# A decoder layer on eight cores: a reordered opening, a ring of ten weight places, and two places instead of three for the upper halves

## The chip, the cores and the metric

The kernel runs on 8 cores of one Trainium2 chip. Every core runs the same program on its own 64 prompt tokens and its own sample request of 8 tokens; no core talks to another. The metric is device time in microseconds of the slowest core; less is better.

## The reference, cut to what matters

```python
u = rmsnorm(h, norm_mix_g); z = u @ w_in
q, k, v, xr, gr = jnp.split(z, split_at, axis=-1)
attn, k_buf, v_buf = attend(q, k, v, l)          # window 128, sinks, position bias
xc, conv_new = causal_conv(xr, conv_prev, conv_w, conv_b)
hr, lru_new = rg_lru(xc, pos, lru_prev, w_gate_a, b_gate_a, w_gate_x, b_gate_x, lru_lambda)
rec = hr * jax.nn.gelu(gr)
mixed = jnp.concatenate([rmsnorm(attn, attn_out_g), rmsnorm(rec, rec_out_g)], axis=-1)
h = h + mixed @ w_out
h = h + jnp.square(jax.nn.relu(rmsnorm(h, norm_mlp_g) @ w_up)) @ w_down
y = rmsnorm(h, final_norm_g)
```

All is fp32. `D_MODEL` is 2048, the MLP is 8192 wide, the recurrent group has 1024 channels in 8 blocks of 128. The recurrence (`rg_lru`) is a linear scan over the tokens whose two gates are products of the convolved input with a 128x128 matrix per block.

## The kernel before, in words

**Slabs.** All weights (180 MB) are cut into 172 slabs of 128 partitions x 2048 fp32, which SyncE's queue loads in the order of use. A slab is split in two for TensorE: ScalarE writes its upper half with a rounding copy (`high(s)`, L740 to L746) into one of `HI_RING` = 3 places `w_hi`, and VectorE writes the rest, `w_raw - w_hi`, over the raw slab (`low(s)`, L971 to L976). A product is then three passes, w_hi with x_hi, w_hi with x_lo, w_lo with x_hi. `high(s)` waits until TensorE has finished slab s - HI_RING, since that slab held the same place:

```python
if s >= HI_RING:
    act.wait_ge(slab_used, s - HI_RING + 1)
A(w_hi[s % HI_RING][:, :], w_raw[PLACE[s]][:, :], ACT.Copy).then_inc(hi_ready, 1)
```

The raw slabs lie in `RING` = 9 places; 9 more join later, when other tiles are done (`JOINS`). A load waits until TensorE has used the slab that lay there.

**Order.** The first 28 slabs are the input projection. Slabs 0, 5, 10, 15, 18, 21, 24 and 27 (`X_SLAB`) are "branches": branch n is recurrent block n over all 536 tokens, 96 matmuls at L490 (`xr`). Between them stand four kv slabs, twice four q slabs and four times two gate (gr) slabs, at L507 (`rows`). Then come 16 slabs of the output projection (8 att, 8 rec), 64 up and 64 down. Each engine's program is written out by hand in this order, and each engine runs its own strictly in order.

**One stage.** From branch n on, the work is: `branch_out(n)` (VectorE, PSUM times the token factors `rb`), `tap0(n)` (ScalarE) and `taps(n)` (VectorE) make the convolution `xc`; `gates(n)` (TensorE, L568) follows a slab or two later and waits for it (`conv_ready`); `gate_tanhs(n)` (ScalarE), `decay(n)` (VectorE), `tau_root(n)` (ScalarE, with a table load for the square root) and `states(n)` (VectorE, the scan) run beside branch n+1. The next slabs are split in between: in the loop over n both engines take the slabs of `slabs_ahead(n)`, from X_SLAB[n] + 2 on. ScalarE runs

```python
gate_tanhs(n - 1); high(ahead.pop(0)); tau_root(n - 1); tap0(n); ...  # L861 to L879
```

and VectorE `decay(n - 1); low(ahead.pop(0)); states(n - 1); branch_out(n); taps(n)` and then the other slabs (L1167 to L1180).

**Opening.** x arrives in eight loads. ScalarE squares each of its 16 tiles (L761) and makes 9 of the 16 tiles `x_hi` (L765), VectorE makes the other 7 (L1015) and all 16 `x_lo` (L1020), GpSimd adds the squares (L952). TensorE starts branch 0 with the first tiles. The sums give one factor per token (`rb`) on all partitions, used by `branch_out`.

**End.** GpSimd also squares and adds the two normed groups (`group_sum`, L954) for their RMSNorm sums, which TensorE takes up at L660 (`mixed_sums`).

Of the kernel before, what the change touches and what calls it, by code (L numbers as in the profile page):

```python
# [17 lines left out]
F32 = mybir.dt.float32  # L18
# [6 lines left out]
P = 128  # L25
# [31 lines left out]


# [19 lines left out]
GATES_AFTER = [4, 3, 3] + [2] * (NB - 3)  # L78
# [15 lines left out]
RING, FROM_ATT, ONCE, FROM_REC = 9, 3, 4, 2  # L94
# [12 lines left out]
HI_RING = 3  # L107
# [23 lines left out]
def _places():  # L131
# [3 lines left out]
    for s in range(SLABS):  # L135
# [3 lines left out]
        else:  # L139
# [13 lines left out]
         ("hist", NB * HIST)]  # L153
# [26 lines left out]

class Steps:
# [11 lines left out]
def hymba_core(nc, weights, x_t, x_own, params, consts, rel_bias, onehot, gy_mask, key_mask, force, w_gates, cache_kt,  # L193
# [70 lines left out]
    forced = sb("forced", [LT], F32, reg_l + 5 * LB)
    rb = sb("rb", [T], F32, reg_l + 6 * LB)
    gate_w = sb("gate_w", [2, 2, P], F32, reg_l + 7 * LB)
    nx_var = sb("nx_var", [T], F32, reg_l + 4 * LB)
    nx_root = sb("nx_root", [T], F32, reg_l + 3 * LB)
    nx_a = sb("nx_a", [T], F32, reg_l + 2 * LB)


    ATT_BYTES = 4 * (NKEY * (2 * PAIRS + 1) + 2 * NKEY_S + 2 * KV * P * 3 + KV * (WINDOW + OWN) + HEADS * OWN
                     + KV * 4 * P + 2 * ROWS_S)
    ATT_BYTES = max(ATT_BYTES, FROM_ATT * SLAB * 4)
    reg_t = region(ATT_BYTES)

    assert T <= LB and ATT_BYTES >= (KT - 5) * LB
    sq = [sb(f"sq{k}", [T], F32, reg_l + k * LB if k < 5 else reg_t + (k - 5) * LB) for k in range(KT)]
# [22 lines left out]
    place_at += [reg_t + i * SLAB * 4 for i in range(FROM_ATT)] + once_at + [reg_l + i * SLAB * 4 for i in range(FROM_REC)]  # L301
# [5 lines left out]
    nrm = small("nrm", [8, 4])  # L307
# [4 lines left out]
    half_b = small("half_b", [2, NB])  # L312
    conv_out = small("conv_out", [NB, 2, HIST])
# [12 lines left out]
    hs_own = others("hs_own", [NB, OWN])  # L326
    stat = small("stat", [6, PAIRS + 1])
# [38 lines left out]
    fsum_ready, mix_sums = sem("fsum_ready"), sem("mix_sums")  # L366
# [4 lines left out]
    dve_step, pool_step = sem("dve_step"), sem("pool_step")  # L371
# [14 lines left out]
    NRM = {"prev": 0, "own": 1, "att": 2, "rec": 3, "mlp": 4, "fin": 5}  # L386
# [7 lines left out]
    def _(sp):  # L394
        x_v = x_t.rearrange("(k p) t -> p k t", p=P)
# [19 lines left out]
        sp.dma_start(par[:, :], params).then_inc(par_landed, 16)  # L415
        for i in range(KT // XG):
# [990 lines left out]
```

## Time and profile before

| | |
|---|---|
| median of 3 runs | 650.4 us (649.98 to 650.93) |
| profiled execution | 650.16 us, span of its slowest core 648.4 us |
| busy share of the span | PE 94%, DVE 84%, ACT 67%, POOL 5% |
| granted TensorE clock, mean of a core | 0.976 to 0.987 of full speed |
| DMA | 190.01 MB, mean 293 GB/s |
| chain that ended last | PE 73%, DVE 11%, DMA 7%, ACT 4% |

PE is TensorE's matmuls, DVE is VectorE, ACT is ScalarE, POOL is GpSimd, SP is SyncE, whose queue issues the loads. The span leaves out some 1.8 us around it. Matmul ends are modelled, so two starts tell more than one duration. A stage is read with the view of stretches: each row gives a stretch of time, the busy time of each engine in it with its number of instructions, TensorE's granted clock, and what the DMA engines did.

### The profile page before, as it was taken

What the parts mean: (1) busy time and instruction counts of PE and PEld (TensorE: products, weight loads), DVE (VectorE), ACT (ScalarE), POOL (GpSimd) and SP (SyncE); (2) the same over time, 40 slices, a digit from 0 to 9 for tenths busy, and PEclk for the clock granted to TensorE, in tenths of its full rate; (3) what the DMA queues carried; (4) which work ended last, traced back from release to release, by engine and by line L of the source; (5) the groups of instructions that cost most, each with busy time, mean ns of one, the idle gap of its engine ahead of it and who ended that gap; (6) DMA issues with size and microseconds to landing.
All of it is one profiled execution on the core that took longest, in us unless ns stands there. A gap on an engine that the chain in (4) does not pass through costs nothing.

```text
span 648.4 us, 7661 instructions; the slowest of 8 cores (645.4 to 648.4 us)
## 1 busy us (share of the span) xinstructions
PE 611.9 (94%) x3013; PEld 415.4 (64%) x3013; DVE 543.6 (84%) x496; ACT 436.9 (67%) x373; POOL 35.3 (5%) x23
## 2 busy tenths in 40 slices
PE   0699999999999978999999999999999999999994
PEld 0686977988798744666666666666656666666652
DVE  6999679797769899989889898898876888888774
ACT  5824686595658664877777777777756767766663
POOL 3800000000010016000000000000000000000000
PEclk9799999999999997999999999999999999999998
DMA  8959859855377979699999999999999999999991
GB/s 230 333 137 320 270 160 275 301 201 203 130 268 255 350 263 331 208 327 347 329 345 347 336 335 330 336 352 343 336 338 334 340 348 342 335 338 337 338 336 40
DMA packets 31173, 190.01 MB, mean 293 GB/s; under 512 B 3705, under 2 KB 6497, under 8 KB 9049
## 3 DMA queue, kind: packets, MB, share of 16 engines
q1 hardware_dynamic: 30190, 188.49, 86.7%
q10 hardware_dynamic: 948, 1.04, 0.6%
q8 instruction: 24, 0.39, 0.2%
q14 instruction: 11, 0.09, 0.1%
HBM read 187.96 MB, written 1.80 MB: 293 GB/s over the span
## 4 chain that ended last, share of the span: by engine, by line
PE 73%; DVE 11%; DMA 7%; ACT 4%; issue 2%; POOL 1%; POOLq 1%; SPq 0%; DVEq 0%; ACTq 0%
PE ps L507 60%; PE ps L490 8%; DMA w_raw<-weights 7%; DVE w_lo L976 4%; PE ps L568 2%; ACT w_hi L746 1%; DVE x_lo L1020 1%; POOL rec L960 1%; PE ps L600 1%; DVE xp L1086 1%; POOLq L1393 1%; DVE x_hi L1015 1%; DVE xc L1062 1%; ACT L787 1%; PE ps L695 1%
## 5 line engine op out<-in xcount | busy, mean ns | idle before, releaser
L976 DVE TENSOR_TENSOR w_lo<-w_raw,w_hi 128x2048 fp32r<-128x2048 f32 x172 | 391.7, 2288 | 55.3 <-ACT w_hi L746 54.7
L746 ACT ACTIVATE w_hi<-w_raw 128x2048 fp32r<-128x2048 f32 x172 | 327.7, 1915 | 112.0 <-PE ps L507 83.1
L507 PE MATMUL ps<-w_hi,hid_lo 128*72 128x512 f32 x256 | 101.5, 397 | 0.0
L507 PE MATMUL ps<-w_hi,hid_hi 128*72 128x512 f32 x256 | 101.2, 395 | 0.1
L507 PE MATMUL ps<-w_hi,u_hi 128*72 128x512 f32 x256 | 101.3, 396 | 0.0
L507 PE MATMUL ps<-w_hi,u_lo 128*72 128x512 f32 x256 | 100.3, 392 | 0.0
L490 PE MATMUL ps<-x_hi,w_hi 128*128 128x268 f32 x256 | 56.6, 304 | 19.7 <-ACT w_hi L746 14.6
L507 PE MATMUL ps<-w_lo,hid_hi 128*72 128x512 f32 x256 | 69.9, 395 | 0.7 <-DVE w_lo L976 0.6
L507 PE MATMUL ps<-w_lo,u_hi 128*72 128x512 f32 x256 | 69.6, 393 | 0.0
L490 PEld LDWEIGHTS ps<-x_hi,w_hi 128*128 128x128 f32 x256 | 42.3, 198 | 21.7 <-ACT w_hi L746 14.6
L490 PE MATMUL ps<-x_lo,w_hi 128*128 128x268 f32 x256 | 54.5, 296 | 0.0
L507 PEld LDWEIGHTS ps<-w_lo,hid_hi 128*72 128x72 f32 x256 | 35.8, 142 | 25.7 <-DVE w_lo L976 3.8
L507 PEld LDWEIGHTS ps<-w_hi,hid_hi 128*72 128x72 f32 x256 | 36.2, 142 | 24.6 <-issue 2.5
L507 PEld LDWEIGHTS ps<-w_hi,hid_lo 128*72 128x72 f32 x256 | 36.4, 142 | 23.0 <-issue 0.6
L507 PEld LDWEIGHTS ps<-w_lo,u_hi 128*72 128x72 f32 x256 | 36.2, 141 | 22.9
L507 PEld LDWEIGHTS ps<-w_hi,u_hi 128*72 128x72 f32 x256 | 36.2, 141 | 21.5
L507 PEld LDWEIGHTS ps<-w_hi,u_lo 128*72 128x72 f32 x256 | 36.2, 141 | 21.4
L490 PEld LDWEIGHTS ps<-x_lo,w_hi 128*128 128x128 f32 x256 | 42.2, 199 | 0.0
L507 PE MATMUL ps<-w_hi,x_hi 128*72 128x512 f32 (+1 forms) x96 | 39.4, 411 | 0.0
L507 PE MATMUL ps<-w_hi,x_lo 128*72 128x512 f32 (+1 forms) x96 | 38.5, 401 | 0.0
L490 PE MATMUL ps<-x_hi,w_lo 128*128 128x268 f32 x256 | 38.2, 293 | 0.0
L490 PEld LDWEIGHTS ps<-x_hi,w_lo 128*128 128x128 f32 x256 | 35.1, 196 | 0.0
(203 smaller groups left out, 569.1 us busy)
## 6 DMA issues: line engine op xcount, KB each, us to landing
w_raw<-weights SPq DMA_DIRECT2D x172, 1024.0 KB, 16.5
x_raw<-x_t SPq DMA_DIRECT2D x8, 536.0 KB, 12.7
gate_w<-w_gates ACTq DMA_DIRECT2D x6, 128.0 KB, 6.7
h<-x_own SPq DMA_DIRECT2D x1, 576.0 KB
gy_dram<-gy SPq DMA_DIRECT2D x1, 512.0 KB
bias_p<-gy_dram SPq DMA_DIRECT2D x8, 48.0 KB
y<-h SPq DMA_DIRECT2D x1, 324.0 KB
forced<-force SPq DMA_DIRECT2D x1, 269.5 KB, 20.1
```

Source lines behind the costliest of these rows:

```text
L490: ins = nc.tensor.matmul(ps[:, half, 0:HALF], w[:, k * P:(k + 1) * P], x[:, k, half * HALF:(half + 1) * HALF], start=k == 0 and x is x_hi ...
L507: ins = nc.tensor.matmul(ps[0:t1 - t0, bank, :], x[:, k0 + j, t0:t1], w[:, j * CB:(j + 1) * CB], start=first and j == 0 and w is wh and x ...
L568: ins = nc.tensor.matmul(ps[:, 2 + 2 * gi + c, 0:w], gate_w[:, n % 2, gi, :], xc[:, c * LH:c * LH + w], start=True, stop=True)
L600: ins = nc.tensor.transpose(ps[:, bank, j * OWN:(j + 1) * OWN], src[0:OWN, j * P:(j + 1) * P], ident[0:OWN, 0:OWN])
L695: ins = nc.tensor.matmul(ps[0:OWN, GAIN_BANKS[j], :], ones[0:1, 0:OWN], gain[0:1, j * CB:(j + 1) * CB], start=True, stop=True)
L746: A(w_hi[s % HI_RING][:, :], w_raw[PLACE[s]][:, :], ACT.Copy).then_inc(hi_ready, 1)
L787: ins = A(dst[:, c * LH:c * LH + w], ps[:, b + c, 0:w], ACT.Tanh, bias=half_b[:, gi, n:n + 1], scale=0.5)
L960: step(nc.gpsimd.tensor_tensor(t[:, 0:w, :], t[:, 0:w, :], t[:, w:2 * w, :], ALU.add))
L976: v.tensor_tensor(w_lo[p][:, :], w_raw[p][:, :], w_hi[s % HI_RING][:, :].bitcast(F32), ALU.subtract).then_inc(lo_ready, 1)
L1015: v.tensor_scalar(x_hi[:, k, :], x_raw[:, k, :], col("g_mix", k), None, ALU.mult).then_inc(xhi_dve, 1)
L1020: v.scalar_tensor_tensor(x_lo[:, k, :], x_raw[:, k, :], col("g_mix", k), x_hi[:, k, :].bitcast(F32), ALU.mult, ALU.subtract).then_inc(xlo_ ...
L1062: ins = v.scalar_tensor_tensor(xc[:, :], xp[:, j:j + LT], col("conv_w", n + j * NB), xc[:, :], ALU.mult, ALU.add)
```

## The change

- **Opening.** ScalarE makes all 16 `x_hi` and no squares at first; VectorE makes all 16 `x_lo`. Slab 0 is loaded and split in two halves, the first ahead of x. x lies in HBM so that each partition's row is one run. Slabs 3 to 9 are issued without a wait for the squares. The squares come later, in place over `x_raw`, in four ScalarE instructions of 2144 columns, and VectorE adds them. `x_raw` moves to other memory.
- **Factors by token.** The sums go to TensorE as 5 products with one column, so the reciprocal square root is taken over 5 columns with the tokens on partitions (`r_tm`). TensorE spreads them over the partitions by 5 products with a diagonal (`spread_r`), inside branch 1. ScalarE copies branch 0 out of PSUM (`raw`) meanwhile. `gates(0)` runs inside branch 1, after its third quarter, and no longer ahead of it.
- **Small masks.** The mask `forced` of 539 columns becomes 8 + 3 columns, at the only places that matter.
- **No GpSimd.** The group's squares are one ScalarE instruction (`mix_square`), and TensorE adds 8 products with one column.
- **Places.** `HI_RING` 3 to 2, `RING` 9 to 10. `slabs_ahead` and the order of `high`, `tau_root` and `tap0` in the loop stay as they were.
- **End.** The products with the last gain move from the end of each down group to three slabs of the last group.

```diff
+CHUNKS = [(0, 112), (112, 112), (224, 112), (PREV0, WINDOW), (OWN0, OWN)]
-GATES_AFTER = [4, 3, 3] + [2] * (NB - 3)
+GATES_AFTER = [0, 4, 3] + [2] * (NB - 3)
-RING, FROM_ATT, ONCE, FROM_REC = 9, 3, 4, 2
+RING, FROM_ATT, ONCE, FROM_REC = 10, 3, 4, 2
-HI_RING = 3
+HI_RING = 2
-S_START = 4
+S_START = 6
...
         sp.dma_start(par[:, :], params).then_inc(par_landed, 16)
+        sp.dma_start(w_raw[0][:, 0:half], weights[0, :, 0:half]).then_inc(first_landed, 16)
         for i in range(KT // XG):
-            sp.dma_start(x_raw[:, XG * i:XG * (i + 1), :], x_v[:, XG * i:XG * (i + 1), :]).then_inc(x_landed[i], 16)
+            sp.dma_start(x_raw[:, XG * i:XG * (i + 1), :], x_t[:, XG * i:XG * (i + 1), :]).then_inc(x_landed[i], 16)
             if i == 1:
-                slab_load(0)
+                sp.dma_start(w_raw[0][:, half:], weights[0, :, half:]).then_inc(slab_landed[0], 16)
+        slab_load(1)
+        slab_load(2)
...
+        for s in range(3, RING):
+            slab_load(s)
         sp.wait_ge(x_whole, 1)
...
@@ xr(n)
+                if n == 1 and k0 == 0:
+                    spread_r()
+                    bias_rows()
+                if n == 1 and k0 == 2 * KS:
+                    gates(0)
...
         def mixed_sums(i, bank):
-            pe.wait_ge(fsum_ready, i + 1)
-            nc.tensor.matmul(ps[0:OWN, bank, 0:1], fsum[:, i, :], ones[:, 0:1], start=True, stop=True).then_inc(mix_sums, 1)
+            pe.wait_ge(mix_squared, i + 1)
+            for k in range(NB):
+                ins = nc.tensor.matmul(ps[0:OWN, bank, 0:1], mix[i][0][:, k, :], ones[:, 0:1], start=k == 0, stop=k == NB - 1)
+            ins.then_inc(mix_sums, 1)
...
@@ ScalarE
         for k in range(KT):
             if k % XG == 0:
                 act.wait_ge(x_landed[k // XG], 16)
-            A(sq[k][:, :], x_raw[:, k, :], ACT.Square).then_inc(x_squared, 1)
-            if k not in X_DVE:
-                A(x_hi[:, k, :], x_raw[:, k, :], ACT.Copy, scale=col("g_mix", k)).then_inc(xhi_act, 1)
+            A(x_hi[:, k, :], x_raw[:, k, :], ACT.Copy, scale=col("g_mix", k)).then_inc(xhi_ready, 1)
+            if k == 1:
+                act.wait_ge(first_landed, 16)
+                A(w_hi[0][:, 0:half], w_raw[0][:, 0:half], ACT.Copy).then_inc(hi_half, 1)
...
+        high(1)
+        high(2)
+        squares(0)
+        squares(1)
+        high(3)
+        squares(2)
+        squares(3)
+        act.wait_ge(slab_used, 1)
+        for i in range(2):
+            ins = A(raw[:, i * HALF:(i + 1) * HALF], ps[:, i, 0:HALF], ACT.Copy)
+        ins.then_inc(raw_out, 1)
+        high(4)
+        root(0, r_tm[:, 0, :], r_tm[:, 1, :])
+        high(5)
...
@@ GpSimd
-            nc.gpsimd.tensor_tensor(sq[0][:, :], sq[0][:, :], sq[k][:, :], ALU.add).then_inc(x_added, 1)
...
@@ VectorE, decay(n)
-            v.tensor_tensor(t_a[:, :], t_a[:, :], forced[:, :], ALU.max).then_inc(tau_forced, 1)
+            v.tensor_tensor(t_a[:, starts], t_a[:, starts], col("forced", 0, STARTS), ALU.max)
+            v.tensor_tensor(t_a[:, edges], t_a[:, edges], col("forced", STARTS, HIST), ALU.max).then_inc(tau_forced, 1)
```

Three places show how the order and the places move. The first is ScalarE beside branch 4, which is slab 18; its upper half lies in `w_hi0` both before and after. `w_raw2` (before) and `w_raw0` (after) hold slab 20. Before:

```order
L790 ACTIVATE t_e_70<-t_a_68,spm_153 128x539 [waits tanh_a]
L791 ACTIVATE t_a_68<-t_a_68,sp2_152 128x539
L746 ACTIVATE w_hi2_65<-w_raw2_113 128x2048 [waits slab_used,slab_landed2]
L795 ACT_TABLE_LOAD
L795 ACTIVATE t_a_68<-t_a_68 128x539 [waits tau_forced]
L772 ACTIVATE xc_67<-xp_66,par_147 128x539 [waits xp_ready]
```

After the change:

```order
L833 ACTIVATE t_e_71<-t_a_69,spm_135 128x539 [waits tanh_a]
L834 ACTIVATE t_a_69<-t_a_69,sp2_134 128x539
L765 ACTIVATE w_hi0_62<-w_raw0_91 128x2048 [waits slab_used,slab_landed0]
L838 ACT_TABLE_LOAD
L838 ACTIVATE t_a_69<-t_a_69 128x539 [waits tau_forced]
L815 ACTIVATE xc_68<-xp_67,par_129 128x539 [waits xp_ready]
```

The order is the same. What moved is the place of slab 20's upper half: from `w_hi2`, last used by slab 17, to `w_hi0`, which branch 4 itself reads.

The second is TensorE at the end of slab 4 and branch 1 (`gate_w` and L568 or L582 are `gates(0)`; `spread` makes the token factors). Before:

```order
L507 MATMUL ps<-w_lo_133,x_hi 72x512 x4
L568 MATMUL ps<-xc,gate_w 128x270
L568 MATMUL ps<-xc,gate_w 128x269
L568 MATMUL ps<-xc,gate_w 128x270
L568 MATMUL ps<-xc,gate_w 128x269
L490 MATMUL ps<-x_hi,w_hi_65 128x268 x2
```

After the change, the end of the first quarter of branch 1:

```order
L599 MATMUL ps<-spread,con 128x112 x3
L599 MATMUL ps<-spread,con 128x128
L599 MATMUL ps<-spread,con 128x72
L604 MATMUL ps<-oneh,relb 8x256
```

The gates no longer stand ahead of branch 1; the factors by token are spread inside it.

The third is VectorE in the opening. Before:

```order
L1020 SCALAR_TENSOR_TENSOR x_lo<-x_raw,par,x_hi 128x536
L1015 TENSOR_SCALAR x_hi<-x_raw,par 128x536
L1020 SCALAR_TENSOR_TENSOR x_lo<-x_raw,par,x_hi 128x536 x2
L1015 TENSOR_SCALAR x_hi<-x_raw,par 128x536
L1020 SCALAR_TENSOR_TENSOR x_lo<-x_raw,par,x_hi 128x536
L976 TENSOR_TENSOR w_lo_129<-w_raw_111,w_hi_63 128x2048
```

After the change:

```order
L1043 SCALAR_TENSOR_TENSOR x_lo<-x_raw,par,x_hi 128x536 x2
L1047 TENSOR_TENSOR w_lo_110<-w_raw_91,w_hi_62 128x1024
L1043 SCALAR_TENSOR_TENSOR x_lo<-x_raw,par,x_hi 128x536 x5
L1051 TENSOR_TENSOR w_lo_110<-w_raw_91,w_hi_62 128x1024
L1043 SCALAR_TENSOR_TENSOR x_lo<-x_raw,par,x_hi 128x536 x9
L1003 TENSOR_TENSOR w_lo_111<-w_raw_92,w_hi_63 128x2048
L1003 TENSOR_TENSOR w_lo_112<-w_raw_93,w_hi_62 128x2048
L1056 TENSOR_TENSOR x_raw<-x_raw 128x2144
L1003 TENSOR_TENSOR w_lo_113<-w_raw_94,w_hi_63 128x2048
```

VectorE has lost seven `x_hi` and got the two halves of slab 0 and, after all of x, the sums of the squares.

## Rows read from the trace of the kernel before

**Rows 1.** The page: busy time of each engine, share of the span.

```profile
PE 611.9 (94%) x3013; PEld 415.4 (64%) x3013; DVE 543.6 (84%) x496; ACT 436.9 (67%) x373; POOL 35.3 (5%) x23
```

**Rows 2.** What TensorE waited for: total us, times, longest.

```profile
PE ps L490 <- ACT w_hi L746: 14.6, 1, 14.6
...
PE ps L660 <- POOL fsum L961: 2.1, 1, 2.1
```

**Rows 3.** Stretches: the opening, then between two branches, then to mixed_sums(1).

```profile
14.60:38.40 23.80, 18.72 (x96) 17.30 (x97) 23.62 (x20) 14.86 (x21) 14.18 (x8) 0.78 0.90 303
38.40:64.80 26.40, 26.40 (x118) 18.69 (x117) 24.28 (x29) 11.36 (x9) 0.00 (x0) 1.00 0.79 232
...
76.70:90.15 13.45, 13.28 (x60) 8.48 (x59) 11.99 (x18) 8.66 (x6) 0.00 (x0) 1.00 0.64 166
...
102.10:115.80 13.70, 13.44 (x63) 8.58 (x62) 12.54 (x18) 8.63 (x7) 0.00 (x0) 1.00 0.99 307
...
127.70:137.20 9.50, 9.50 (x54) 6.89 (x53) 8.20 (x26) 6.87 (x11) 0.00 (x0) 1.00 0.66 229
...
149.00:157.80 8.80, 8.80 (x46) 6.03 (x45) 6.04 (x15) 5.49 (x7) 0.00 (x0) 1.00 0.67 238
...
169.70:182.40 12.70, 12.70 (x50) 8.15 (x49) 11.18 (x20) 5.03 (x5) 0.22 (x1) 0.87 0.63 221
...
194.30:201.40 7.10, 7.10 (x33) 4.80 (x31) 5.94 (x16) 5.45 (x5) 0.00 (x0) 1.00 0.69 238
...
213.20:254.10 40.90, 34.07 (x143) 20.07 (x141) 38.62 (x49) 26.26 (x22) 13.83 (x4) 0.92 0.90 306
```

**Rows 4.** Timeline, ScalarE beside branch 4: start, us, instruction, idle before.

```profile
141.81 1.92 ACT L746 ACTIVATE w_hi<-w_raw 128x2048 fp32r<-128x2048 f32 x1
143.75 1.28 ACT L795 ACT_TABLE_LOAD   x1
145.04 0.66 ACT L795 ACTIVATE t_a<-t_a 128x539 f32<-128x539 f32 x1
151.41 0.84 ACT L772 ACTIVATE xc<-xp,par 128x539 f32<-128x539 f32 x1 [5.72 <-DVE xp L1056]
```

**Rows 5.** Timeline, VectorE beside branch 4 and after it.

```profile
145.55 2.29 DVE L976 TENSOR_TENSOR w_lo<-w_raw,w_hi 128x2048 fp32r<-128x2048 f32 x1
147.76 0.72 DVE L1084 SCALAR_TENSOR_TENSOR t_x<-xp,t_a 128x539 f32<-128x539 f32 x1
...
150.47 0.44 DVE L1051 TENSOR_TENSOR xp<-ps,rb 128x268 f32<-128x268 f32 x1
...
152.37 2.41 DVE L1062 SCALAR_TENSOR_TENSOR xc<-xp,par,xc 128x539 f32<-128x539 f32 x3 [0.99 <-ACT xc L772]
```

**Rows 6.** The chain that ended last: start, us, what; the slab after branch 4, gates(4).

```profile
149.03 2.76 PE ps L507 x12
...
155.99 1.82 PE ps L568 x8
```

**Rows 7.** Stretches after two idle gaps of TensorE, and the last slabs.

```profile
242.00:248.80 6.80, 6.45 (x16) 3.40 (x17) 6.80 (x5) 4.02 (x3) 6.64 (x3) 0.55 0.99 326
...
255.00:258.20 3.20, 3.20 (x10) 1.69 (x9) 2.88 (x5) 2.12 (x3) 0.00 (x0) 0.50 0.98 340
616.00:639.70 23.70, 22.80 (x93) 12.02 (x91) 17.15 (x9) 13.09 (x7) 0.00 (x0) 1.00 0.66 232
```

**Rows 8.** Timeline, VectorE in the opening, without and with GpSimd's sums beside it.

```profile
8.28 0.78 DVE L1020 SCALAR_TENSOR_TENSOR x_lo<-x_raw,par,x_hi 128x536 fp32r<-128x536 f32 x1 [1.03 <-ACT x_hi L765]
...
17.35 1.85 DVE L1020 SCALAR_TENSOR_TENSOR x_lo<-x_raw,par,x_hi 128x536 fp32r<-128x536 f32 x1
```

**Rows 9.** Timeline of down slabs: ScalarE, VectorE, then TensorE's last four of a slab.

```profile
521.18 1.92 ACT L746 ACTIVATE w_hi<-w_raw 128x2048 fp32r<-128x2048 f32 x1 [0.83 <-PE ps L507]
523.13 2.29 DVE L976 TENSOR_TENSOR w_lo<-w_raw,w_hi 128x2048 fp32r<-128x2048 f32 x1 [0.46 <-ACT w_hi L746]
525.52 1.08 PE L507 MATMUL ps<-w_lo,hid_hi 128*72 128x512 f32 x4
```

More of the change, by code:

```diff
@@ L112 @@
 XG = 2
-X_DVE = [1, 3, 5, 7, 9, 11, 13]
-S_START = 4
-SQ_POOL = 12
-def x_by_act(k):
-    return k + 1 - sum(i <= k for i in X_DVE)
+S_START = 6
+X_HALF = KT // 2
+SQ = 4
 def slabs_ahead(n):
@@ L263, in hymba_core @@
     hs = xp[:, HIST:CONV_IN]
[L264 to L278, printed above, removed]
+    spread = sb("spread", [T], F32, reg_l + LB)
     att = part(reg_t, reg_t + ATT_BYTES)
@@ L757, in _ @@
         act.wait_ge(par_landed, 16)
+        half = SLAB // 2
         for k in range(KT):
@@ L1029, in _ @@
-        for s in range(2, S_START):
-            low(s)
-        dve.wait_ge(x_sums, 1)
-        for half in range(2):
-            ins = v.tensor_scalar(nx_var[:, half * HALF:(half + 1) * HALF], ps[:, 2 + half, 0:HALF], 1.0 / D_MODEL, EPS,
-                                  ALU.mult, ALU.add)
-        ins.then_inc(var_ready, 1)
-        rsqrt(0, nx_var[:, :], nx_a[:, :], nx_root[:, :], rb[:, :]).then_inc(rb_ready, 1)
-        dve.wait_ge(rb_ready, 1)
-        def by_token():
-            dve.wait_ge(gy_summed, 1)
-            v.tensor_copy(r_of("prev", P), ps[:, 4, 0:1])
-            v.tensor_copy(r_of("own"), ps[0:OWN, 4, 1:2]).then_inc(r_own_ready, 1)
-            v.tensor_tensor(gy[0:HEADS, :], ps[0:HEADS, 5, BANK - GY:BANK], gym[0:HEADS, :], ALU.add).then_inc(gy_ready, 1)
+            if k == 1:
+                dve.wait_ge(hi_half, 1)
+                v.tensor_tensor(w_lo[0][:, 0:half], w_raw[0][:, 0:half], w_hi[0][:, 0:half].bitcast(F32), ALU.subtract)\
+                    .then_inc(lo_half, 1)
@@ new lines, in _, with add_squares @@
+            if k == 6:
+                dve.wait_ge(hi_ready, 1)
+                v.tensor_tensor(w_lo[0][:, half:], w_raw[0][:, half:], w_hi[0][:, half:].bitcast(F32), ALU.subtract)\
+                    .then_inc(lo_ready, 1)
+        def add_squares(n, i):
+            return v.tensor_tensor(x_raw[:, 0:n, :], x_raw[:, 0:n, :], x_raw[:, i:i + n, :], ALU.add)
+        low(1)
+        low(2)
+        dve.wait_ge(x_squared, 2)
+        step(add_squares(SQ, SQ))
+        low(3)
+        for i in (2, 3):
+            dve.wait_ge(x_squared, i + 1)
+            step(add_squares(SQ, i * SQ))
@@ L1048, in branch_out @@
+        dve.wait_ge(r_tm_ready, 1)
+        for c, (t0, n) in enumerate(CHUNKS):
+            ins = v.tensor_scalar(spread[0:n, t0:t0 + n], ident[0:n, 0:n], r_tm[0:n, 2, c:c + 1], None, ALU.mult)
+        ins.then_inc(spread_ready, 1)
+        low(5)
+        dve.wait_ge(gy_summed, 1)
+        v.tensor_tensor(gy[0:HEADS, :], ps[0:HEADS, 5, BANK - GY:BANK], gym[0:HEADS, :], ALU.add).then_inc(gy_ready, 1)
+        dve.wait_ge(rb_ready, 1)
         def branch_out(n):
-            dve.wait_ge(slab_used, X_SLAB[n] + 1)
```

218 lines of the change are left out of this document (117 added, 101 removed).

## The prediction
> **What bounds the kernel now.** I read the page first: TensorE is busy for 94% of the span [rows 1], so a gain can only come from its gaps. The list of its waits shows two worth naming: 14.6 us for the first half of branch 0's operands, and 2.1 us for GpSimd's sum of squares [rows 2]. The stretches then cut the run at the branches [rows 3]. In the first stretch TensorE works 18.72 of 23.80 us and at a mean clock of 0.78; between two branches (the six stretches from 76.7 to 201.4) it is idle for at most 0.3 us each; up to mixed_sums(1) it loses 6.8 of 40.90 us. After that it runs without gaps until the last slabs, where it is idle for 0.9 of 23.70 us because the loads come late [rows 7]. So TensorE sets the end, and the question for each edit is what it makes TensorE wait for.
>
> The timelines show how thin the cover is between branches. Beside branch 4, ScalarE splits slab 20 at 141.81, loads a table and takes the square root, done at 145.70 [rows 4]. VectorE then splits at 145.55, runs the scan from 147.76, and starts branch_out(4) at 150.47, 1.4 us after branch 4 ended at about 149.0 [rows 3, 5]. The taps end at 154.78 [rows 5], gates(4) start at 155.99 [rows 6]. Everything from 141.8 to 149 is hidden beside the branch; only 1.2 us of slack is left behind it.
>
> I make the sum against the profiled execution, 650.16 us, which lies 0.2 us under the median of the three runs, 650.4 us. Differences under 0.2% (1.3 us) I count as no change.
>
> **Two places for upper halves.** This is the largest term. Slab X+2 after a branch X now shares its place with the branch itself, so `high(X+2)` waits for the end of the branch. On ScalarE the table load, tau_root and tap0 stand behind it; on VectorE `low(X+2)`, states and branch_out do. All that was hidden beside the branch now comes after it. Counted from the end of branch 4: ScalarE's split 0.1 to 2.0 (1.92, [rows 4]); table and root to 4.0 (143.75 to 145.70, beside VectorE's split); VectorE's split to 4.35 (2.29); the scan and its copies to 7.05 (147.76 to 150.47, 2.71); branch_out to 8.0 (150.47 to 151.41); tap0 to 8.85; taps to 11.35 (151.41 to 154.78 for both, 3.37, [rows 4, 5]). TensorE reaches gates(4) at 7.0 as before [rows 6] and waits 4.4 us. The gates take 1.82, so branch 5 starts at 13.2, not 8.8 [rows 3]: +4.4.
>
> The same count for the other stages, against the lengths in [rows 3]; small copies are estimates by their columns from tap0's 0.84 and from 0.72 per 539 columns:
> - After branch 6 nothing else stands between: 13.2 for 7.1, +6.1.
> - After branch 5 gates wait for o, whose copies (0.7) stand behind two splits: 8.85 + 3.85 + 0.75 + 1.82 = 15.3 for 12.7, +2.6.
> - After branch 3 the scores (904 columns, 1.3) stand ahead of the gates on VectorE, and the next split comes 0.5 late: 15.2 for 9.5, +5.7.
> - After branch 2 the wait falls on its third slab: its upper half stands behind tap0 and the copies of q, ready at 11.5, its lower half at 14.0; it ends at 15.0, then gates 1.8 and one slab 2.8 [rows 6]: 19.6 for 13.7, +5.9.
> - After branch 1 the same, 1.4 later, since gates(0) now run inside branch 1 and their tanhs end after it: 21.0 for 13.5, +7.5.
> - After branch 7: mixed_sums(0) waits for branch_out(7), 5.3 us; slab 31's upper half stands behind gate_tanhs(7), 1.6; slab 34's lower half behind the last scan, 3.7; smaller waits 1.7. The stretch then takes 44.7, with mixed_sums fed by ScalarE and no longer late, for 40.9, +3.8.
>
> Sum: +36.0 us. The ends are 28 (each stage keeps the 1.2 us of slack) and 42 (1 us more of hops per stage).
>
> ScalarE's table load stands on this chain. Its row shows 1.28 us and the root starting 0.01 us after it [rows 4]. The Trainium skill (ScalarE: Activation LUTs, What ACT_TABLE_LOAD costs) puts a switch of tables at about 2.66 us, a drain included. By it the root would come 1.4 later, 1.05 of it behind VectorE's split, seven times: the sum would be some 7 us more. I take the row.
>
> **The clock.** Two gaps of about 3 us ended at 242.05 and 254.0. After them the granted clock was at the lower of its two levels, 1.2 of 2.4 GHz: a mean of 0.55 over 6.8 us, 0.50 over 3.2 us [rows 7]. That cost 3.1 and 1.6 us, a mean of 2.3. The six gaps between branches are 4 to 6 us long, so I charge 2.3 each, 13.8, and 3.5 for the two longest after branch 7, where the second is partly hidden: +17.3. The gaps' own clock in the old stretch is inside its 40.9. The ends are 0 (no fall) and 26 (3.1 each and 7).
>
> **The opening.** With GpSimd's sums beside it, an x_lo took 1.85 us, without them 0.78 [rows 8]; VectorE is busy 23.6 of 23.8 us [rows 3] and sets branch 0's pace. Afterwards ScalarE makes 16 x_hi of 0.7 and VectorE 16 x_lo of 0.78, so the loads set it: 5.5 MB at 303 GB/s [rows 3] and a start of some 4 us put the last of x at about 22, its x_lo at 26. Branch 0 starts near 11, not 14.65, and ends near 30, not 38.4: 8 us. Some is given back. Four kv slabs take 22.2 (26.40 less the gates' 1.82 and some 2.4 of sums and factors). The squares now stand behind two splits on ScalarE and end near 42, VectorE's sums near 49.6, and TensorE waits 2.8 for them. Branch 1 starts near 56, not 64.8, but holds the gates and the spread, 3.4 us, and ends near 71.3, not 76.7: -5.4. The ends are -9 (branch 0 at 27) and -1 (at 33, the clock low throughout).
>
> **The late phase.** A down slab shows the loop of two places: the split starts at 521.18, VectorE's ends at 525.42, TensorE needs it at 525.52 [rows 9]. In the changed kernel the slab that the split then waits on is the one just ended, so this is the whole margin: 0.1 us, no wait. In the up phase VectorE evacuates PSUM (0.7) ahead of one split in four, and I charge 0.2 for each of 16 groups, +3.2. The tenth place loads one slab further ahead, which removes the 0.9 us at the end: the ring can give no more than this. Together +2 (ends -1 and +13, 0.1 for each of 128 slabs).
>
> **At no cost.** The small masks save VectorE some 0.8 us per block, but `decay` lies beside the branch and the split behind it waits for the branch's end anyway; without that cover they would be worth what they save. The factors by token shorten a chain that ends before TensorE asks for it. The later gain products are the same instructions behind splits with slack. The two loads of slab 0 and the unheld loads of slabs 3 to 9 pass nothing that TensorE waits for.
>
> **Sum.** 650.2 + 36.0 + 17.3 - 5.4 + 2 = 700.1: **700 us**.
>
> **Rivals.**
> 1. *Two places are enough.* If the splits behind a branch fit its slack, the stages stay as they are, the opening gives 5.4, GpSimd's wait and the clock after it 3.7 [rows 2, 7], the end 0.9: 650.2 - 10.0 = 640 us, faster. It is decided by the 1.2 us of slack: it holds if the scan is no later than that. For it: ScalarE is busy only 67% [rows 1]. Against: the order of the instructions, which leaves ScalarE nothing to do but wait. The Trainium skill (Trainium Kernel Development and Optimization, Best Practices) recommends double buffers for performance; by it two places would do, and this would be the time. Chance 0.06.
> 2. *The late phase falls short too.* If hops cost 0.2 us per slab more than the margin, 128 slabs add 26: 726 us. For it: the margin is 0.1 us. Against: each hop in [rows 9] is short and steady. Chance 0.06.
> 3. *The clock stays up.* The gaps come, but without the fall: 683 us. Against: both gaps of 3 us had one [rows 7]. Chance 0.08.
> 4. My forecast, with all sizes between their ends: 0.80.
>
> **Range and chances.** From 678 (rival 3 with a better opening) to 718 (the clock's and the stages' upper ends together). Left out are rival 1, rival 2 and the tails of the ends, 0.2 in all. Faster 0.06, from rival 1; within 0.2% 0.02, where an opening gain would just meet the stages; slower 0.92.
>
> **What would show it.** After each branch from 1 to 6, ScalarE's split starts within 0.2 us of the branch's end, and TensorE has one gap of 4 to 6 us, ended by gates' convolution (3, 4, 6), by o (5) or by w_hi (1, 2). The stretches between branches have the lengths above plus a stretch of low clock. Branch 1 ends near 71. x_lo takes 0.78 throughout. In the down phase TensorE has no gaps. The forecast is wrong if tau_root and the scan still run beside the branch, or if TensorE's gaps there stay under 1 us.

## The result and the profile after

The changed kernel took 711.5 us (median; three of its four runs lie between 711.2 and 711.6) beside 650.6 us for the kernel before, run with it: a ratio of 1.0935, 95% interval 1.0914 to 1.0957. The forecast was 700 us with a range of 678 to 718.

In some runs of either kernel the cores of a die have a lower granted clock and the run takes some per cent longer; such runs are left out of every ratio given here. In the three that are left of the changed kernel one pair of cores was granted a clock of 0.81 for long stretches and set the time, while the same kernel run again later (`after_again` below), without such a pair, took 704.2 us beside 650.3, a ratio of 1.0845 (1.0818 to 1.0871). So the change costs 54 us, and some 7 us of the first result are that pair's clock. The profile of one of the three shows the pair. Its busy line, and then three of its cores, the pair and one more (span and mean granted clock):

```profile
PE 643.5 (91%) x3053; PEld 430.8 (61%) x3053; DVE 523.7 (74%) x511; ACT 443.7 (63%) x375; POOL 0.2 (0%) x4
```

```profile
core 0: 708.6 us, clock 0.919
core 1: 709.5 us, clock 0.920
core 2: 701.2 us, clock 0.958
```

Against [rows 1] TensorE is busy 31.6 us longer for almost the same products (40 small ones more), and its share has still fallen from 94% to 91%: there are new gaps, and there is a slower clock. I read the stages from `after_again`, whose slowest core has a span of 702.3 us. First what TensorE waited for (total us, times, longest):

```profile
PE ps L521 <- ACT w_hi L765: 15.8, 6, 5.4
PE ps L499 <- ACT w_hi L784: 13.2, 1, 13.2
PE ps L582 <- DVE xc L1105: 10.2, 2, 5.8
PE ps L680 <- DVE xp L1099: 5.2, 1, 5.2
...
PE ps L521 <- DVE w_lo L1003: 4.1, 3, 3.4
...
PE ps L582 <- ACT o L893: 3.8, 1, 3.8
PE ps L582 <- DVE probs_s L1151: 3.6, 1, 3.6
PE ps L591 <- DVE x_raw L1056: 3.5, 1, 3.5
```

Beside the start, where [rows 2] had one wait worth naming, these rows have seven. The stretches place them (the last three numbers of a row are TensorE's granted clock, the DMA share and GB/s). The cuts are those of [rows 3]: the kv slabs, branch 1, after branches 1 to 6 (one branch row among them), after branch 7 up to mixed_sums(1), then all the rest behind it:

```profile
28.70:59.50 30.80, 26.11 (x107) 18.88 (x108) 22.34 (x22) 18.21 (x13) 0.00 (x0) 0.89 0.95 303
59.50:75.00 15.50, 15.50 (x118) 14.69 (x117) 5.96 (x11) 6.86 (x10) 0.00 (x0) 1.00 0.79 272
75.00:97.60 22.60, 16.19 (x62) 9.61 (x60) 16.79 (x26) 13.80 (x13) 0.00 (x0) 0.85 0.55 152
109.60:129.80 20.20, 14.99 (x63) 9.40 (x62) 14.96 (x20) 10.56 (x9) 0.00 (x0) 0.92 0.72 240
141.60:157.80 16.20, 11.21 (x54) 7.47 (x53) 12.54 (x29) 11.25 (x16) 0.00 (x0) 0.91 0.54 195
...
170.10:184.50 14.40, 9.97 (x45) 6.50 (x43) 10.29 (x18) 10.09 (x11) 0.00 (x0) 0.92 0.62 220
...
197.10:213.70 16.60, 12.78 (x50) 8.14 (x48) 13.12 (x20) 8.89 (x8) 0.00 (x0) 0.87 0.43 147
213.70:226.90 13.20, 13.20 (x98) 13.09 (x97) 2.65 (x8) 4.86 (x8) 0.00 (x0) 0.90 0.89 304
226.90:241.85 14.95, 9.18 (x34) 5.79 (x33) 11.41 (x20) 11.17 (x11) 0.00 (x0) 0.83 0.60 213
...
254.70:304.60 49.90, 39.49 (x156) 24.27 (x154) 37.57 (x53) 29.25 (x25) 0.00 (x0) 0.79 0.74 252
305.60:693.60 388.00, 386.09 (x1698) 227.19 (x1697) 330.32 (x195) 275.99 (x185) 0.00 (x0) 0.99 0.94 321
```

Each stretch after a branch is some 4 to 9 us longer than its row before. Stretch less TensorE's busy time is the waiting: 6.4, 5.2, 5.0, 4.4, 3.8 and 5.8 us after branches 1 to 6. More busy time for the same products is the clock, which these rows give as 0.83 to 0.92. The timelines of ScalarE and VectorE behind branch 4 (start, us, instruction, idle before) answer to [rows 4, 5]:

```profile
170.34 1.92 ACT L765 ACTIVATE w_hi<-w_raw 128x2048 fp32r<-128x2048 f32 x1 [8.45 <-PE ps L499]
172.27 1.28 ACT L838 ACT_TABLE_LOAD   x1
173.56 0.65 ACT L838 ACTIVATE t_a<-t_a 128x539 f32<-128x539 f32 x1
178.21 0.84 ACT L815 ACTIVATE xc<-xp,par 128x539 f32<-128x539 f32 x1 [3.99 <-DVE xp L1099]
```

```profile
172.35 2.29 DVE L1003 TENSOR_TENSOR w_lo<-w_raw,w_hi 128x2048 fp32r<-128x2048 f32 x1 [7.83 <-ACT w_hi L765]
174.56 0.71 DVE L1129 SCALAR_TENSOR_TENSOR t_x<-xp,t_a 128x539 f32<-128x539 f32 x1
...
177.26 0.44 DVE L1095 TENSOR_TENSOR xp<-ps,rb 128x268 f32<-128x268 f32 x1
...
179.16 2.41 DVE L1105 SCALAR_TENSOR_TENSOR xc<-xp,par,xc 128x539 f32<-128x539 f32 x3 [0.99 <-ACT xc L815]
```

ScalarE stood still for 8.45 us until branch 4 ended near 170.2, and VectorE for 7.83 behind it. The whole chain then runs after the branch, and the taps end at 181.57, 11.4 us after it.

### The profile page after: what moved, and what is told of

Same layout as the page of the kernel before. It is cut to its first block, busy times and chain, and to the rows that moved or that the text cites. A ratio compares the mean times of both kernels' runs of the same rounds, so it can differ in the third digit from the quotient of the medians.

```text
span 709.5 us, 7716 instructions; the slowest of 8 cores (696.3 to 709.5 us)
## 1 busy us (share of the span) xinstructions
PE 643.5 (91%) x3053; PEld 430.8 (61%) x3053; DVE 523.7 (74%) x511; ACT 443.7 (63%) x375; POOL 0.2 (0%) x4
## 4 chain that ended last, share of the span: by engine, by line
PE 74%; DVE 12%; ACT 6%; DMA 3%; issue 2%; SPq 2%; DVEq 0%; ACTq 0%
PE ps L521 56%; PE ps L499 13%; DVE w_lo L1003 5%; ACT w_hi L765 4%; PE ps L582 3%; DMA w_raw<-weights 3%; DVE xp L1131 1%; DVE x_raw L1056 1%; DVE xc L1105 1%; SPq L425 1%; DVE t_x L1129 1%; PE ps L714 1%; PE ps L619 1%; DVE xp L1095 0%; ACT xc L815 0%
## 5 line engine op out<-in xcount | busy, mean ns | idle before, releaser
L499 PE MATMUL ps<-x_hi,w_hi 128*128 128x268 f32 x256 | 60.1, 320 | 13.3 <-ACT w_hi L784 12.1
L499 PE MATMUL ps<-x_lo,w_hi 128*128 128x268 f32 x256 | 56.9, 307 | 0.0
L499 PEld LDWEIGHTS ps<-x_hi,w_hi 128*128 128x128 f32 x256 | 46.5, 218 | 15.7 <-ACT w_hi L784 12.1
L521 PE MATMUL ps<-w_hi,x_hi 128*72 128x512 f32 (+1 forms) x96 | 44.0, 458 | 12.3 <-ACT w_hi L765 12.3
L521 PEld LDWEIGHTS ps<-w_lo,u_hi 128*72 128x72 f32 x256 | 33.8, 141 | 27.3 <-DVE w_lo L1003 10.2
L521 PEld LDWEIGHTS ps<-w_lo,hid_hi 128*72 128x72 f32 x256 | 32.5, 143 | 27.8 <-DVE w_lo L1003 15.0
L499 PEld LDWEIGHTS ps<-x_lo,w_hi 128*128 128x128 f32 x256 | 45.2, 215 | 0.0
L521 PE MATMUL ps<-w_hi,x_lo 128*72 128x512 f32 (+1 forms) x96 | 42.9, 447 | 0.0
L582 PE MATMUL ps<-xc,gate_w 128*128 128x270 f32 (+1 forms) x64 | 23.9, 536 | 14.1 <-DVE xc L1105 8.5
```

Source lines behind the costliest of these rows:

```text
L499: ins = nc.tensor.matmul(ps[:, half, 0:HALF], w[:, k * P:(k + 1) * P], x[:, k, half * HALF:(half + 1) * HALF], start=k == 0 and x is x_hi ...
L521: ins = nc.tensor.matmul(ps[0:t1 - t0, bank, :], x[:, k0 + j, t0:t1], w[:, j * CB:(j + 1) * CB], start=first and j == 0 and w is wh and x ...
L582: ins = nc.tensor.matmul(ps[:, 2 + 2 * gi + c, 0:w], gate_w[:, n % 2, gi, :], xc[:, c * LH:c * LH + w], start=True, stop=True)
```

## Experiments

Each kernel ran on the same chip beside the kernel before (649.4, 649.0 and 650.3 us on the three chips); across chips I compare the ratios. The first four are of one chip.

**Three places again** (`three_places`), all else as changed:

```diff
-RING, FROM_ATT, ONCE, FROM_REC = 10, 3, 4, 2
+RING, FROM_ATT, ONCE, FROM_REC = 9, 3, 4, 2
-HI_RING = 2
+HI_RING = 3
...
@@ ScalarE
+        high(S_ATT + 2)
         for s in range(S_ATT, SLABS):
@@ VectorE
+        low(S_ATT + 2)
         for s in range(S_ATT, SLABS):
```

> The changed kernel with three places for upper halves and nine raw places again (one split more ahead of the output projection, as before the change); everything else as changed. Theory (the two places carry the whole loss): the stretches between branches go back to 13.5, 13.7, 9.5, 8.8, 12.7 and 7.1 us, TensorE has no gap over 1 us after a branch, and the clock there stays at 1.00. What is left of the change is the opening (branch 1 ends at 75.2 instead of 76.7, -1.5) and GpSimd's sum with the slow stretch behind it (-3.7): about 645 us (642 to 650). Rival (the new opening, the squares on ScalarE or the sums by TensorE cost a good part): over 660 us.

652.6 to 655.4 us, a ratio of 1.0076 (1.0052 to 1.0101). That is above the expected 642 to 650 us. The places do carry 50 of the 54 us. But the rest of the change does not win 5 us, it loses 5. A core with a span of 649.2 us shows where, in the stretches after branches 1 and 2, and in ScalarE's timeline about branch 1's end (near 74.7):

```profile
74.70:96.40 21.70, 15.33 (x61) 9.20 (x60) 18.32 (x27) 14.98 (x14) 0.00 (x0) 0.84 0.61 156
108.45:122.00 13.55, 13.42 (x62) 8.55 (x61) 11.33 (x13) 8.63 (x7) 0.00 (x0) 1.00 0.88 283
```

```profile
75.87 0.84 ACT L834 ACTIVATE t_a<-t_a,sp 128x539 f32<-128x539 f32 x1
76.59 1.92 ACT L765 ACTIVATE w_hi<-w_raw 128x2048 fp32r<-128x2048 f32 x1
...
85.66 5.50 ACT L765 ACTIVATE w_hi<-w_raw 128x2048 fp32r<-128x2048 f32 x3
```

After branch 2 all is as before (13.55 us), and TensorE's list of waits names no xc, o or scores any more; but after branch 1 the stretch is 21.70 instead of 13.45 [rows 3], with 6.4 us of waiting, although there is a third place. Slab 7's split starts at 76.59 because the tanhs of gates(0) end only then, and slab 8's split waits behind root, scan and tap0 until 85.66. That is gates(0) late inside branch 1, not the places.

**Two places in the kernel before** (`before_two`):

```diff
-RING, FROM_ATT, ONCE, FROM_REC = 9, 3, 4, 2
+RING, FROM_ATT, ONCE, FROM_REC = 10, 3, 4, 2
-HI_RING = 3
+HI_RING = 2
-        high(S_ATT + 2)
-        low(S_ATT + 2)
```

> The kernel before with two places for upper halves and ten raw places, and nothing else of the change. Theory: it carries the same loss alone, 711.5 less the 645 expected of the changed kernel with three places, on top of 650.6: about 716 us (708 to 724), with gaps of 3 to 6 us after branches 1 to 6. Rival (the gaps come from the meeting of the places with the new opening, gates(0) inside branch 1 above all): under 700 us.

709.2 us, a ratio of 1.0926 (1.0905 to 1.0948): two places alone cost 60 us. Its stretch after branch 1 is 19.9 us, from 79.6 to 99.5, with this wait in it:

```profile
90.80 0.70 PE L507 MATMUL ps<-w_hi,x_hi 128*72 128x512 f32 x1 [5.14 <-ACT w_hi L746]
```

So against the 13.45 of [rows 3] the places alone add 6.4 us, gates(0) alone 8.2, and both together 9.1: two causes of one wait, which do not add. In the changed kernel the places add only 0.9 there, 5.5 us of the 10 by which they cost more here; some 3 more are branch 1's start, its first product at 67.5 instead of 64.4.

**Another order around the split that waits** (`order_mended`, run on two chips):

```diff
@@ ScalarE
-                high(ahead.pop(0))
                 tau_root(n - 1)
+                high(ahead.pop(0))
@@ VectorE
                 decay(n - 1)
-                low(ahead.pop(0))
                 states(n - 1)
             branch_out(n)
+            if n:
+                low(ahead.pop(0))
```

> The changed kernel, two places and ten raw places, with another order in the loop: ScalarE takes the square root ahead of the split of slab X+2, VectorE runs the scan and branch_out ahead of its split. Theory (not the number of places but what stands behind the split that waits makes the gaps): counted from a branch's end, ScalarE's split ends at 2.0, tap0 at 2.9, VectorE's split at 4.4, the taps at 6.9, where TensorE reaches gates(4) at 7.0, so no gap after branch 4; left are about 1.9 us each after 1 and 2 (lower half of the third slab behind the taps), 1 after 3, 1.6 after 6, and 4.7 after branch 7 (splits of slabs 31 and 34): some 12 us with what clock falls, on 645 and 2.5 of the late phase: about 660 us (650 to 672). Rival (two places are too few in any order): over 690 us.

> The changed kernel with two places and the order of the loop mended, once more: 665 us (660 to 670), as its undisturbed run showed, some 38 less than the changed kernel. Rival (that run was an exception): 678 us.

665.3 us (one run), then 664.9 and 667.3, with a ratio of 1.0252 (1.0218 to 1.0287). Order alone, with two places, takes back 38 of the 54 us. After branch 1 TensorE still waits 5.2 us in three pieces, all for halves of slabs, and after branch 2 1.6. No wait is left after branch 4; gates(3) and gates(6) wait a little, gates(5) for o, which stands behind two splits (TensorE's timeline):

```profile
142.62 2.06 PE L582 MATMUL ps<-xc,gate_w 128*128 128x270 f32 x8 [0.63 <-DVE probs_s L1151]
...
163.63 2.05 PE L582 MATMUL ps<-xc,gate_w 128*128 128x270 f32 x8
...
189.62 2.06 PE L582 MATMUL ps<-xc,gate_w 128*128 128x270 f32 x8 [2.75 <-ACT o L893]
...
210.30 2.09 PE L582 MATMUL ps<-xc,gate_w 128*128 128x270 f32 x8 [1.18 <-DVE xc L1105]
```

**The gaps filled, not shortened** (`filled`):

```diff
+        FILL = {1: 12, 2: 12, 3: 14, 4: 14, 5: 14, 6: 14}
+
+        def fill(n):
+            pe.wait_ge(xp_ready, n + 1)
+            for i in range(FILL[n]):
+                nc.tensor.matmul(ps[:, i % 2, :], x_hi[:, 0, 0:P], x_hi[:, 1, 0:BANK], start=True, stop=True)
...
+                if n in (1, 2) and j == 2:
+                    fill(n)
                 slab(s)
...
+                    if n > 2:
+                        fill(n)
                     gates(n)
```

> The changed kernel with 80 extra products of 512 columns, whose results nothing reads, put where TensorE waits after branches 1 to 6 (12 ahead of the third slab after branches 1 and 2, 14 ahead of the gates of 3 to 6, each run of them once branch_out has read the branch). It shortens no wait. Theory (the idle gaps pull the clock down, and what the clock costs is apart from the gaps): the stretches of 0.50 after branches 2 to 6 and the 0.81 of one pair of cores go away, only those near 50 us and after branch 7 stay; the clock's 26 us on the slowest core mostly come back: about 690 us (683 to 698). Rival (the clock falls for a reason that lies in the work itself, not in the idle time): 711 us or more.

695.0 us, a ratio of 1.0697 (1.0673 to 1.0721). Beside 1.0845 of the changed kernel this is about 9.6 us (0.0148 of 650) back, for work that nobody reads. TensorE's timeline at gates(3), (4) and (6), in the changed kernel and then in the filled one:

```profile
154.65 3.75 PE L582 MATMUL ps<-xc,gate_w 128*128 128x270 f32 x8 [3.58 <-DVE probs_s L1151]
...
181.63 3.48 PE L582 MATMUL ps<-xc,gate_w 128*128 128x270 f32 x8 [4.42 <-DVE xc L1105]
...
238.47 3.96 PE L582 MATMUL ps<-xc,gate_w 128*128 128x270 f32 x8 [5.77 <-DVE xc L1105]
```

```profile
155.00 2.06 PE L582 MATMUL ps<-xc,gate_w 128*128 128x270 f32 x8 [0.32 <-DVE probs_s L1162]
...
180.59 2.09 PE L582 MATMUL ps<-xc,gate_w 128*128 128x270 f32 x8
...
232.96 2.09 PE L582 MATMUL ps<-xc,gate_w 128*128 128x270 f32 x8
```

The same eight products take 3.5 to 4.0 us behind an idle gap and 2.1 behind a filled one. Over them the mean granted clock is 0.53, 0.59 and 0.50 in the changed kernel, so mostly or all at the lower level, 1.2 of 2.4 GHz, and 1.00 at the same three places in the filled one. So the clock is a cost of its own, and at these three places the idle time ahead brings it on. The expected 690 was counted from 711, and from 704 more should have come back; but the fills leave TensorE idle for 2.4, 2.2 and 2.4 us after branches 1, 2 and 6.

The next four are of another chip.

**Root ahead of the split, on ScalarE alone** (`root_first`):

```diff
-                high(ahead.pop(0))
                 tau_root(n - 1)
+                high(ahead.pop(0))
```

> The changed kernel, two places, with one line moved: ScalarE takes the square root (and loads its table) ahead of the split of slab X+2; VectorE's order is untouched. Theory (the chain after a branch runs over VectorE's split, which ends at 4.35, and the root, done at 4.0, is hidden beside it): no change, 709 to 713 us, the scan starts where it did. Rival (a switch of tables costs some 2.7 us with its drain, so the root is 1 us behind VectorE's split): 7 us faster, about 704.

707.8 us, a ratio of 1.0893 (1.0867 to 1.0920): no gain, 3 us worse if anything. ScalarE's root and split and VectorE's split and scan behind branch 4, which now ends near 174.4:

```profile
166.86 0.66 ACT L838 ACTIVATE t_a<-t_a 128x539 f32<-128x539 f32 x1
174.59 1.92 ACT L765 ACTIVATE w_hi<-w_raw 128x2048 fp32r<-128x2048 f32 x1 [7.08 <-PE ps L499]
```

```profile
176.61 2.29 DVE L1003 TENSOR_TENSOR w_lo<-w_raw,w_hi 128x2048 fp32r<-128x2048 f32 x1 [8.62 <-ACT w_hi L765]
178.82 0.72 DVE L1129 SCALAR_TENSOR_TENSOR t_x<-xp,t_a 128x539 f32<-128x539 f32 x1
```

The root is done 7 us before the branch ends, and the scan still starts 4.2 us after ScalarE's split, as it did (170.34 to 174.56). The chain runs over VectorE's split; the table load beside it costs nothing. The Trainium skill (ScalarE: Activation LUTs, What ACT_TABLE_LOAD costs) puts a switch at about 2.66 us with its drain; by an estimate from that figure this kernel would have gained some 7 us. It did not, and the load's row is 1.28 us with the root 0.01 behind it [rows 4]: the measurement decides.

**Nine raw places** (`ring_nine`), `RING` 10 to 9 with two places:

> The changed kernel with two places and nine raw places instead of ten. Theory (the tenth place gives at most the 0.9 us of late loads at the end): 711.5 to 713 us, with that wait back in the last slabs. Rival (the tenth place carries some of the loads through the stops after the branches and is worth more): over 714 us.

704.0 us, a ratio of 1.0843 (1.0822 to 1.0864) where the changed kernel has 1.0845: the tenth place is worth nothing that can be measured. The wait in the last slabs did not come back either: TensorE is busy for all of the last 23.6 us. (The times expected were counted from 711.)

**gates(0) earlier** (`gates_early`), on top of three places:

```diff
             if n == 1:
                 pe.wait_ge(raw_out, 1)
+                spread_r()
+                bias_rows()
...
-                if n == 1 and k0 == 0:
-                    spread_r()
-                    bias_rows()
-                if n == 1 and k0 == 2 * KS:
+                if n == 1 and k0 == KS:
                     gates(0)
@@ ScalarE
+            if n == 1:
+                high(ahead.pop(0))
             if n:
                 gate_tanhs(n - 1)
...
-                high(ahead.pop(0))
+                if n > 1:
+                    high(ahead.pop(0))
                 tau_root(n - 1)
+                if n == 1:
+                    high(ahead.pop(0))
@@ VectorE
+                if n == 1:
+                    low(ahead.pop(0))
                 decay(n - 1)
-                low(ahead.pop(0))
+                if n > 1:
+                    low(ahead.pop(0))
                 states(n - 1)
             branch_out(n)
+            if n == 1:
+                low(ahead.pop(0))
```

> The changed kernel with three places and nine raw places, and the work around gates(0) moved: the factors are spread ahead of branch 1, gates(0) follow its second quarter instead of its third, and both engines split slab 7 ahead of gate_tanhs(0) and decay(0), slab 8 behind the root and behind branch_out(1). Theory (the 6.4 us that TensorE still waits after branch 1 with three places, and the slow stretch behind them, come from gates(0) late inside branch 1, whose tanhs end at 77, 2 us after the branch): the tanhs now end at about 73.5, before the branch does; up to 1 us of waiting is left; 655.4 less 7 is about 648.5 us (646 to 651). Rival (VectorE is full there with three splits, decay, scan and taps, so the wait only moves): over 653 us.

646.5 us, a ratio of 0.9963 (0.9948 to 0.9978), some 7 us less than with three places alone (1.0076). The last tanh ends at 74.0, ahead of branch 1 (near 75). The stretch after that branch:

```profile
75.00:89.45 14.45, 13.23 (x61) 8.39 (x60) 14.01 (x22) 10.06 (x9) 0.00 (x0) 1.00 0.60 152
```

It has 1.2 us of waiting instead of 6.4, at the full clock. So the theory of the late gates(0) holds; which of the three moves would be enough wasn't tried.

**Squares earlier as well** (`both_early`), on top of that:

```diff
@@ ScalarE
+        squares(0)
         high(1)
+        squares(1)
         high(2)
-        squares(0)
-        squares(1)
-        high(3)
         squares(2)
         squares(3)
+        high(3)
@@ VectorE
         low(1)
-        low(2)
         dve.wait_ge(x_squared, 2)
         step(add_squares(SQ, SQ))
-        low(3)
+        low(2)
...
-        low(4)
+        low(3)
         step(add_squares(2, 2))
         add_squares(1, 1).then_inc(x_whole, 1)
+        low(4)
```

> The kernel with the early gates(0), and the squares earlier too: ScalarE squares the first four tiles before it splits slab 1, the next four before slab 2, the rest before slab 3; VectorE adds them as they come and splits slab 4 behind the sums. Theory: the last sum is there near 45, when TensorE has finished its third kv slab (45.5), so the wait of 3.7 us and the slab at half clock behind it (8.5 instead of 5.6) go: another 6 us, about 642.5 us (640 to 645), faster than the kernel before by 1%. Rival (the squares delay the splits of slabs 1 and 2, and TensorE waits there): 647 us or more.

639.8 us, a ratio of 0.9856 (0.9831 to 0.9881): the fastest here, faster than both kernels. Once slab 1's upper half is there, which TensorE still waits for (1.1 us on this core), the three kv slabs, the sums and the fourth slab (29.7 to 53.0) run without a gap:

```profile
29.70:53.00 23.30, 23.30 (x107) 16.83 (x108) 22.02 (x22) 15.05 (x11) 0.00 (x0) 1.00 0.99 319
```

Two more are of a third chip.

**The changed kernel once more** (`after_again`), unedited:

> The changed kernel once more, on another chip, as the reference for the runs with two places. In its first runs one pair of cores had a granted clock of 0.81 for 160 us and set the time, 709.5 us of span beside 696 to 703 of the six other cores. Theory (that level is not the kernel's): all cores near 696 to 703, 700 to 705 us in all. Rival (the stops after the branches bring it about): 711 us again, one pair of cores slower than the rest.

704.2 us, all cores between 696.9 and 702.3 us. So the kernel's program alone doesn't bring the 0.81 about; what does stays open.

**Two places with everything mended** (`two_best`): the order of `order_mended`, early squares, the spread ahead of branch 1 and gates(0) after its second quarter, with ten raw places:

> Two places and ten raw places, with all orders mended: the root, the scan and branch_out ahead of the split that waits, the squares early, the factors spread ahead of branch 1 and gates(0) after its second quarter. Theory (each place fewer costs what the splits still wait): against the kernel with three places and both early, 639.8, it keeps about 2.8 us of waiting for o after branch 5, 1.2 after 6, 0.6 after 3, 2 to 3 after 1 and 2, 2 more after branch 7, 1.8 at the first up slabs, and 2 in the late phase: about 652 us (647 to 657). Rival (with the right order two places are as good as three, and the tenth raw place gives something): 641 us or less.

657.8 us (one run), a little above the expected range and some 18 more than `both_early`. In the best order tried for each, two places still wait more than three: for lower halves 9.8 us against 5.2, for upper halves 3.5 against 1.5, for o 2.8 against none in the lists of waits. The loop's order differs between the two, and three places in the order of `two_best` were not run, so the 18 us are not the place's alone for certain.

## Why the prediction came out as it did

Term by term against `after_again`, whose span stands 53.9 us above that of the kernel before:

| term | forecast | measured |
|---|---|---|
| waits after branches 1 to 6 | +32.2 | +30.2 (30.6 less 0.4 in [rows 3]) |
| clock there and in branches 2 to 7 | +13.8 | +13.0 (TensorE's busy time 74.3 for 64.8; the branches, between the rows, 74.7 for 71.2) |
| after branch 7, waits and clock | +7.3 | +7.1 (49.9 for 40.9, less 1.9 for the sums of the next row) |
| sums of the groups' squares, 8 products for one | not in the sum | +2.7 (1.94 and 1.01 for 0.09 and 0.15) |
| opening, up to branch 1's end | -5.4 | -1.7 (75.0 for 76.7) |
| late phase | +2 | +2.6 (388.0 for 385.4) |
| sum | +49.9 | +53.9 |

**The chain behind a branch** is as counted: the split starts with the branch's end, the scan behind VectorE's split, and the taps end 11.4 us after branch 4, forecast 11.35. The total of the waits is closer than its parts, and that is luck: after branch 1 they are 1.3 us less than forecast, after branch 2 0.9 less, after branch 5 1.2 more (3.8 for 2.6). The waits are ended by w_hi after 1 and 2, by xc after 4 and 6, by o after 5. After 3 it is the scores' copy, which the working had and the list of signs did not, and two waits are a little under the 4 us named. `order_mended` shows that the cause is what stands behind the waiting split, and `three_places` that a third place removes it.

**The clock** was charged by 2.3 us per gap, and 13.0 us were found where 13.8 were forecast; `filled` shows that idle time brings it on. The 2.3 was read from two gaps "of about 3 us"; the second of them was 2.1 us long. Rival 3 (the clock stays up, 683 us) is out.

**The opening is the term of the sum that was mis-sized**, by 3.7 us; in all, 704.2 stands 4.2 above the forecast. Branch 0 ended at 28.7, even before the forecast 30, and x_lo took 0.70 to 0.78 us throughout, as the list of signs had it. But TensorE then waited 1.25 us for slab 1's upper half and 3.5 for the sums (2.8 forecast), and no clock was charged behind that wait. VectorE's adds and what followed on TensorE, in `after_again`:

```profile
48.18 2.02 DVE L1056 TENSOR_TENSOR x_raw<-x_raw 128x1072 f32<-128x1072 f32 x2
```

```profile
29.93 0.50 PE L521 MATMUL ps<-w_hi,x_hi 128*128 128x512 f32 x1 [1.25 <-ACT w_hi L765]
...
50.34 1.92 PE L591 MATMUL ps<-con,x_raw 128*112 128x1 f32 x10 [3.46 <-DVE x_raw L1056]
52.12 0.77 PE L521 MATMUL ps<-w_hi,x_hi 128*128 128x512 f32 x1
```

The ten one-column instructions took 1.8 us at half the clock and the fourth slab 7.4 instead of 5.6 us, so branch 1 started at 59.5, not 56. `both_early` gets it back, all but the wait for slab 1's upper half.

**A term that the sum lacks.** The groups' squares are now added by 8 products instead of one, and the working gave that no time. TensorE's timeline at mixed_sums(0):

```profile
262.87 2.08 PE L680 MATMUL ps<-con,o 128*72 128x1 f32 x16 [5.21 <-DVE xp L1099]
```

From their start to the next slab it is 1.94 us, where the one product of the kernel before took 0.09; at mixed_sums(1), without a gap ahead, it is 1.01 for 0.15. That is 2.7 us more. With the opening's 3.7 it makes 6.4, of which the forecast missed only 4, because the other terms together came out 2.4 smaller.

**A wrong attribution, hidden by the sum.** The step "after branch 1 the same, 1.4 later" put 6.1 of the 7.5 us to the places and 1.4 to gates(0). `three_places` shows 8.2 us there from gates(0) alone. The sum doesn't feel it, since the two causes share one wait, but the value of the rest of the change does: -5.4 and -3.7 were forecast for opening and GpSimd, and +5 was measured. Rival 1 is out: two places are not enough. The Trainium skill (Trainium Kernel Development and Optimization, Best Practices) recommends double buffers for performance, to overlap DMA with compute. Read as a rule that two places do for what ScalarE writes and TensorE reads, as rival 1 took it, it fails here: the step from three places to two costs some 18 us in the best orders tried and 50 to 60 in the orders of the two kernels, and the measurement decides. Rival 1's time, 640 us, was wrong too, since three places with the rest of the change gave 654.

**The late phase** kept its margin (rival 2, 726 us, is out), and TensorE has no gap in the down slabs. **The ring** was given 0.9 us at most and brings nothing measurable: with nine places the wait at the end is gone as well.

The remaining 7 us between 704.2 and 711.5 are the 0.81 clock of one pair of cores, of which the forecast had nothing; the six other cores of that run end at 696 to 703 us.

## What to carry to other kernels

Taking a buffer from a ring costs what stands behind the instruction that now waits, on every engine that runs in order: list that work and count it from the moment of release. Where places are short, put everything that doesn't need the place ahead of the wait; here order alone was worth 38 of 54 us. Count also the small products that replace another engine's work. When two edits could each cause the same wait, undo them one at a time: a sum that fits can hide that both do.

## What the hardware showed that was not expected

A third clock level. In the profiled first run cores 0 and 1 were granted 0.81 from about 130 to 290 us, apart from stretches at 0.50: neither half nor full clock. Branch 3 on core 1:

```profile
130.30:143.50 13.20, 13.20 (x98) 13.20 (x97) 5.00 (x8) 6.84 (x9) 0.00 (x0) 0.81 0.33 114
```

The same branch takes 11.8 us at 1.00 in `after_again`. Cores 2 to 5 of the same run had 1.00 in this stretch. From 130 to 290 us TensorE was busy for 138.67 us on core 1 and 130.28 on core 5, at mean clocks of 0.75 and 0.91.

The Trainium skill (TensorE: Matmul & The Clock Gate, Seeing it yourself) names a peak-current limit that takes a whole die to 13/16 of the clock, 0.81. The trace agrees in the level and differs in the extent: two cores of the die had it and the other two did not. In one run of `filled`, of 760.1 us, all four cores of die 0 had it, by their mean clocks of 0.80 to 0.81. No run here shows what triggers it.

The length of a gap alone does not settle the fall to the lower level. In `filled` 2.38 us of idle time stood ahead of the fills after branch 1 and again after branch 6: the 12 fills after the first ran at a mean granted clock of 0.50, in 5.49 us, the 14 after the second at 1.00, in 3.53.
